# A hybrid decoder trunk in float32: the norm's per-token scale moves from the inputs of the projections to their outputs

## The diff under test

`XH` and `XL` are now made from `HT` times the gain alone, without the per-token scale `R`. The scale is multiplied on what comes out: on the gate's banks before the silu (`gate_scaled`), on the silu's result before it is multiplied with the up banks (`silu_scaled`), on `u` as its banks are emptied, twice on `V` (the product of two projections) and once on the convolution's result `T`. `V` lies in `S` and no longer in `R`, so `R` keeps the scale. All these multiplies are VectorE's; the emptying of `u`'s banks goes from ScalarE to VectorE. In `norm` the upper parts follow each add, the squares run 12 tiles behind, GpSimd makes the first six low parts, and TensorE's sums and spreads stand between the first products. At the start the transposes and the first products no longer wait for the scale.

```diff
+FIRST = 6
+LAG = 12
...
-        V = R
+        V = S
...
             def upper(k, i):
                 tb, c = divmod(i, DC)
-                act.wait_ge(xn_tmp, XN * k + i + 1)
-                act.activation(XH[:, c, cols(tb)], ring(i), ACT.Copy).then_inc(xn_hi, 1)
+                act.activation(XH[:, c, cols(tb)], HT[:, c, cols(tb)], ACT.Copy, scale=GAIN[:, k, c:c + 1]
+                               ).then_inc(xn_hi, 1)
...
             def lower(k, i):
                 tb, c = divmod(i, DC)
                 dve.wait_ge(xn_hi, XN * k + i + 1)
-                dve.tensor_tensor(XL[:, c, cols(tb)], ring(i), f(XH[:, c, cols(tb)]), ALU.subtract
-                                  ).then_inc(xn_low[1], 1)
+                dve.scalar_tensor_tensor(XL[:, c, cols(tb)], HT[:, c, cols(tb)], GAIN[:, k, c:c + 1],
+                                         f(XH[:, c, cols(tb)]), ALU.mult, ALU.subtract).then_inc(xn_low, 1)
...
+                for i in range(XN + LAG):                       # ScalarE, in norm
+                    if i < XN:
+                        act.wait_ge(down_free, TILES * d + i + 1)
+                        upper(k, i)
+                    if i >= LAG:
+                        squares(*divmod(i - LAG, DC))
...
+                for c in range(FIRST):                          # GpSimd, in norm
...
+                    pool.tensor_scalar(S[:, part], HT[:, c, 0:TW], GAIN[:, k, c:c + 1], None, ALU.mult
+                                       ).then_inc(xn_gain, 1)
...
+                    pool.tensor_tensor(XL[:, c, 0:TW], S[:, part], XH[:, c, 0:TW].bitcast(F32), ALU.subtract
+                                       ).then_inc(xn_low_first, 1)
...
-                        if tb > 0 and j == 4:                   # TensorE, last_down
-                            norm_sums(free, k, tb - 1)
-                        if tb == 1 and j == DC - 1:
-                            norm_spread(k, 0)
-                return {(0, 1, 5): lambda: norm_spread(k, 1), (0, 1, 6): lambda: norm_sums(free, k, 2),
-                        (1, 1, 2): lambda: norm_spread(k, 2)}
+                return {(0, 1, 7): lambda: norm_sums(d, k, 0), (1, 1, 2): lambda: norm_spread(k, 0),
+                        (1, 1, 5): lambda: norm_sums(d, k, 1), (2, 0, 1): lambda: norm_spread(k, 1),
+                        (2, 1, 0): lambda: norm_sums(d, k, 2), (2, 1, 7): lambda: norm_spread(k, 2)}
...
+                def gate_scaled(n, tb):                         # VectorE, ffn
...
+                    dve.tensor_tensor(T[:, cols(tb)], AB[0][tb][:, 0:TW], R[:, cols(tb)], ALU.mult
+                                      ).then_inc(banks_free[0], 1)
+
+                def silu_scaled(n, tb):
+                    dve.wait_ge(silu_done, 3 * n + (silus + tb + 1))
+                    dve.tensor_tensor(S[:, cols(tb)], S[:, cols(tb)], R[:, cols(tb)], ALU.mult).then_inc(gated, 1)
...
                     split_lo(2, n + (down - 1))
                     for tb in range(TB):
+                        gate_scaled(n, tb)
+                    for tb in range(TB):
                         add_block(n + (down - 1), tb, weights=(0, n + (wg + 1)) if tb == 1 else None)
+                        if tb == 0:
+                            for b in range(TB):
+                                silu_scaled(n, b)
                         mul(n, tb)
...
+                for n in range(2):                              # VectorE, each conv chunk
+                    dve.tensor_tensor(V[:, :], V[:, :], R[:, :], ALU.mult).then_inc(v_scaled, 1)
+                    dve.wait_ge(v_scaled, 2 * c + n + 1)
...
                 tap(T[:, SEQ:NT], buf[:, :, 0], 0)
+                dve.tensor_tensor(T[:, :], T[:, :], R[:, :], ALU.mult).then_inc(z_scaled, 1)
+                dve.wait_ge(z_scaled, c + 1)
```

More of the change, by code:

```diff
@@ L180, in hybrid_trunk @@
         HL = sb("HL", [P, 2, NT], F32R)
+        R = sb("R", [P, NT])
+        V = S
         st = ExitStack()
+        BRAW = sb("BRAW", [P, 2, GP, C16], F32, st)
+        st2 = ExitStack()
+        PAR = sb("PAR", [96, P], F32, st2)
+        st2.close()
         PROD = sb("PROD", [P, 2, GP, C16], F32, st)
@@ L268, in hybrid_trunk @@
         xn_hi = sem("xn_hi")
-        xn_low = [sem("xn_low_pool"), sem("xn_low_dve")]
-        xn_tmp = sem("xn_tmp")
+        xn_low = sem("xn_low")
+        xn_low_first = sem("xn_low_first")
+        xn_gain = sem("xn_gain")
+        silu_done = sem("silu_done")
+        gated = sem("gated")
+        v_scaled = sem("v_scaled")
+        z_scaled = sem("z_scaled")
         sq_done = sem("sq_done")
@@ L323, in cols, with normed @@
             return slice(tb * TW, (tb + 1) * TW)
-        def ring(i):
-            return (S, T)[i % 6 // 3][:, (i % 3) * TW:(i % 3 + 1) * TW]
+        def normed(k, tb):
+            return spread_free, min(3 * (tb + 1), S8 + 1) if k == 0 else S8 + 1 + TB * (k - 1) + tb + 1
         OB = [(AB[0][0], AB[0][1]), (AB[1][0], AB[1][1]), (AB[0][2], AB[1][2])]
@@ L358, in x_bank @@
             return AB[1][2], s - 1
-        def by_dve(i):
-            return i < 5 or i % 3 == 2
-        vector_blocks = sum(map(by_dve, range(XN)))
         def low_count(k, i):
[L368 to L376, removed]
+            if k == 0:
+                return xn_low, i + 1
+            if i < FIRST:
+                return xn_low_first, FIRST * (k - 1) + i + 1
+            return xn_low, XN + (XN - FIRST) * (k - 1) + i - FIRST + 1
         def take(eng, unit, bank=0):
@@ L448, in _ @@
             load_named(("u", 3))
-            wait_xn(sp, 1)
+            sp.wait_ge(acc_done, (DC - 1) * TB)
             for ri, name in enumerate(("state_ssm_re", "state_ssm_im")):
@@ L570, in down_tile @@
                     pe.wait_ge(par_free, 3)
+                elif isinstance(d, int) and d in (DOWNC, DOWN2) and tb == 0 and j < 2:
+                    pe.wait_ge(*normed(1 if d == DOWNC else 2, TB - 1))
                 elif isinstance(free, Unit):
@@ L636, in project_two, with norm_sums @@
                                 after[tb, group[-1], c]()
-            def norm_sums(free, k, tb):
-                pe.wait_ge(banks_free[free.slot], free.full(tb))
+            def norm_sums(d, k, tb):
+                if tb < 2:
+                    pe.wait_ge(down_free, last_tile(d))
+                else:
+                    pe.wait_ge(spread_free, S8 + 1 + TB * (k - 1) + tb - 1)
                 pe.wait_ge(acc_done, (DC - 1) * (TB * (k - 1) + tb + 1))
@@ L646, in norm_sums @@
                     at = tb * TW + q * QW
-                    last = pe.matmul(AB[1][tb][0:QW, TW + q:TW + q + 1], R[:, at:at + QW], ONES[:, 0:1],
+                    last = pe.matmul(DB[tb % 2][0:QW, TW + q:TW + q + 1], R[:, at:at + QW], ONES[:, 0:1],
                                      start=True, stop=True)
@@ L655, in norm_spread, with last_down @@
                     pe.wait_ge(diag_done, 4 * (TB * (k - 1) + tb) + q + 1)
-                    last = pe.matmul(AB[1][tb][:, q * QW:(q + 1) * QW], ONES[0:QW, :], R[0:QW, at:at + QW],
+                    last = pe.matmul(DB[tb % 2][:, q * QW:(q + 1) * QW], ONES[0:QW, :], R[0:QW, at:at + QW],
                                      start=True, stop=True)
                 last.then_inc(spread_full, 1)
-            def last_down(d, free, k):
+            def last_down(d, k):
                 down_start(d)
@@ L719, in x_next, with spreads_read @@
                     x_spread(s)
+            def spreads_read(n):
+                pe.wait_ge(spread_free, n)
             def parameters():
@@ L732, in parameters @@
                     last.then_inc(par_full, 1)
[L734 to L741, removed]
+            x_next((0, 1, 2), ())
+            ffn("1", DOWN1, 0, {(0, 0, 3): lambda: x_next((3,), (0,)), (0, 0, DC - 1): lambda: x_next((4,), (1,)),
+                                (0, 1, 3): lambda: x_next((5,), (2,)), (0, 1, DC - 1): lambda: x_next((), (3,)),
+                                (1, 0, 1): lambda: x_next((6,), (4,)), (1, 0, 4): lambda: x_next((7,), (5,)),
+                                (1, 0, 6): lambda: x_next((8,), ()), (1, 0, DC - 1): lambda: spreads_read(5), (1, 1, 1): lambda: x_next((), (6,)),
+                                (1, 1, 4): lambda: x_next((), (7,)), (1, 1, DC - 1): lambda: x_next((), (8,)),
+                                (2, 0, DC - 1): lambda: spreads_read(S8 + 1)}, parameters)
+            after = last_down(DOWN1 + NF - 1, 1)
             project_two((UNITS[("u", 0)], UNITS[("u", 1)]), (WEIGHTS[("u", 0)], WEIGHTS[("u", 1)]), 1, after)
@@ L898, in norm, with squares @@
             def norm(k, d, free_unit):
[L900 to L908, removed]
+                def squares(tb, c):
+                    i = DC * tb + c
+                    if i >= 3:
+                        block, q = divmod(i - 3, DC)
+                        act.wait_ge(acc_done, (DC - 1) * (TB * (k - 1) + block) + max(q, 1))
+                    act.activation(SQ[:, (i % 3) * TW:(i % 3 + 1) * TW], HT[:, c, cols(tb)], ACT.Square
```

(155 more changed lines are left out.)

17 lines of the change are left out of this document (1 added, 16 removed).

## The computation

```python
# 1024 prompt tokens and 8 decode tokens (1032 columns here), D_MODEL 1024, D_FF 2816, all float32
def rmsnorm(x, g):
    r = lax.rsqrt(jnp.mean(x * x, axis=-1, keepdims=True) + EPS)
    return x * r * g

def swiglu(x, w_gate, w_up, w_down):
    return (jax.nn.silu(x @ w_gate) * (x @ w_up)) @ w_down

def decoder_layer(x, ...):
    h = x + 0.5 * swiglu(rmsnorm(x, ffn1_norm), ffn1_w_gate, ffn1_w_up, ffn1_w_down)
    p = rmsnorm(h, mix_norm) @ w_in              # columns: u, x_conv, gate_b, gate_c, 512 each
    s_out = s5_mixer(u, ...)                     # diagonal state-space scan, gelu, sigmoid gate
    v = gate_c * x_conv                          # gated convolution over 3 tokens
    z = conv_w[0] * v[t-2] + conv_w[1] * v[t-1] + conv_w[2] * v[t]
    c_out = gate_b * z
    h = h + concatenate([s_out, c_out]) @ w_out
    h = h + 0.5 * swiglu(rmsnorm(h, ffn2_norm), ffn2_w_gate, ffn2_w_up, ffn2_w_down)
    return h                                     # then a last rmsnorm, and the new states
```

## Where the time went without the edit

| what | before |
|---|---|
| median of 3 runs | 1997.56 us (1995.38 to 1998.28) |
| span of the profiled execution | 1993.1 us |
| TensorE matmuls (PE) busy | 1904.5 us, 96% |
| VectorE (DVE) busy | 1121.4 us, 56% |
| ScalarE (ACT) busy | 436.9 us, 22% |
| GpSimd (POOL) busy | 327.9 us, 16% |

### One profiled run, no edit

How to read it: one execution, slowest core, us unless ns; L and a number is a source line. 1 busy time by engine, 2 the same in 40 slices (tenths; PEclk the granted TensorE clock), 3 DMA queues, 4 the chain that set the end, 5 groups by cost and what they waited for, 6 DMA issues and landing times.

```text
span 1993.1 us, 31625 instructions
## 1 busy us (share of the span) xinstructions
PE 1904.5 (96%) x12073; PEld 1879.7 (94%) x12073; DVE 1121.4 (56%) x2048; ACT 436.9 (22%) x767; POOL 327.9 (16%) x468
## 2 busy tenths in 40 slices
PE   6999999999999998898999888999999999999997
PEld 5999999999999998798999887999999999999996
DVE  6556454555555455713774677454545555555547
ACT  5321211111111112422111334112121111111113
POOL 3388200000000002403993014000000000000000
PEclk8999999999999998999999999999999999999998
DMA  4122211111111211153115320212121111111112
GB/s 147 40 64 80 63 32 61 33 49 46 38 57 32 63 42 54 45 84 88 43 38 112 100 74 0 64 33 64 32 63 32 61 34 48 47 36 58 32 53 86
DMA packets 142514, 110.97 MB, mean 56 GB/s; under 512 B 6210, under 2 KB 131714, under 8 KB 142324
## 3 DMA queue, kind: packets, MB, share of 16 engines
q1 hardware_dynamic: 141716, 106.94, 18.8%
q0 software_dynamic: 736, 3.19, 0.6%
HBM read 97.03 MB, written 13.09 MB: 55 GB/s over the span
## 4 chain that ended last, share of the span: by engine, by line
PE 47%; DVE 6%; SPq 2%; issue 1%; ACT 1%; POOL 1%; DMA 0%; DVEq 0%; POOLq 0%; ACTq 0%
PE bank L556 10%; PE bank L558 10%; PE bank L557 10%; PE bank_down L556 5%; PE bank_down L558 5%; PE bank_down L557 5%; DVE HT L1226 2%; DVE T L1465 1%; SPq L481 1%; DVE OUT L1540 1%; SPq L473 1%; POOL R L1609 0%; DVE WL L1212 0%; DVE HL L1217 0%; PE bank L811 0%
## 5 line engine op out<-in xcount | busy, mean ns | idle before, releaser
L1228 DVE SCALAR_TENSOR_TENSOR HT<-bank_down,HT 128x344 f32<-128x344 f32 x1036 | 533.5, 516 | 651.6 <-PE bank_down L558 651.3
L556 PE MATMUL bank<-XH,WH 128*128 128x344 f32 x2496 | 807.0, 323 | 29.5 <-DVE XL L1249 15.8
L558 PE MATMUL bank<-XH,WL 128*128 128x344 f32 x2496 | 800.7, 321 | 0.0
L557 PE MATMUL bank<-XL,WH 128*128 128x344 f32 x2496 | 800.6, 321 | 0.0
L556 PEld LDWEIGHTS bank<-XH,WH 128*128 128x128 f32 x2496 | 472.1, 189 | 38.5 <-issue 18.0
L558 PEld LDWEIGHTS bank<-XH,WL 128*128 128x128 f32 x2496 | 472.0, 189 | 0.0
L557 PEld LDWEIGHTS bank<-XL,WH 128*128 128x128 f32 x2496 | 471.9, 189 | 0.0
L556 PE MATMUL bank_down<-HH,WH 128*128 128x344 f32 x1178 | 380.5, 323 | 8.4 <-DVE HT L1226 4.8
L558 PE MATMUL bank_down<-HH,WL 128*128 128x344 f32 x1178 | 377.4, 320 | 0.0
L557 PE MATMUL bank_down<-HL,WH 128*128 128x344 f32 x1178 | 377.0, 320 | 0.0
L885 ACT ACTIVATE HH<-T 128x344 fp32r<-128x344 f32 x156 | 75.3, 491 | 930.3 <-DVE T L1308 883.6
(11 more groups left out here) (188 smaller groups left out, 1077.5 us busy)
## 6 DMA issues: line engine op xcount, KB each, us to landing
RAW<-in_ffn_w_gate SPq DMA_DIRECT2D x44, 512.0 KB, 5.7
RAW<-in_ffn_w_up SPq DMA_DIRECT2D x44, 512.0 KB, 6.7
RAW<-in_ffn_w_down SPq DMA_DIRECT2D x44, 512.0 KB, 3.7
RAW<-in_w_in SPq DMA_DIRECT2D x16, 512.0 KB, 4.1
X<-in_x_prompt SPq DMA_DIRECT2D x8, 512.0 KB, 8.4
RAW<-in_w_out SPq DMA_DIRECT2D x8, 512.0 KB, 3.5
out_y_prompt<-OUT SPq DMA_DIRECT2D x8, 512.0 KB, 2.6
ca_scratch<-CA POOLq DMA_DIRECT2D x1, 2304.0 KB, 7.9
```

Of the source, the lines that this page charges most:

```text
L556: pe.matmul(out, wh, xh, start=first, stop=False)
L557: pe.matmul(out, wh, xl, start=False, stop=False)
L558: return pe.matmul(out, wl, xh, start=False, stop=last)
L1228: ins = dve.scalar_tensor_tensor(ht, tile, scale, ht, ALU.mult, ALU.add)
```

## Measured

Run time went up by 1.5%.

| what | before | after |
|---|---|---|
| median, on the same chip | 1996.47 us (4 runs) | 2024.28 us (2020.56 to 2027.97, 4 runs) |
| ratio to before | 1 | 1.0151, 95% interval 1.0134 to 1.0167 |
| span of the profiled execution | 1993.1 us | 2023.9 us |
| TensorE matmuls busy | 1904.5 us | 1911.9 us |
| VectorE busy | 1121.4 us | 1230.0 us |

The change makes the kernel slower by some 30 us: the ratio gives 0.0151 of 1996 us, the two profiled executions lie 30.8 us apart, the medians of the table 27.8 us. These are TensorE's waits over the whole span of the kernel after, in the form of the earlier trace rows: what it waited for, total us, times, longest.

What follows compares the result with a forecast made beforehand. TensorE was taken to bound the kernel. Terms of -28 us (start and norms), +26 us (networks) and +8 us (convolution) sum to +6 us; with a little possible GpSimd stretching, the forecast was 2005 us, range 1986 to 2024 us.

Steps and rivals of the forecast that it cites:

- The pause in the networks: Between token blocks 0 and 1, three silu multiplies (1.36 us) exceed 0.70 us slack, stopping TensorE about 0.6 us in 42 slices: +26 us.
- The multiplies on the gate's banks: In the feed-forward networks, these multiplies stand where VectorE is idle and cost nothing.
- The convolution's passes: Three more passes per convolution chunk, about 1.36 us each, fully exposed where TensorE already waits for T and weights' low part: +8 us.
- The gain at the start and the norms: Ahead of the projections, TensorE's waits for XL and the sums in R (32.8 us) go, some 5 us stays: -28 us.
- The strongest way to the other side: In the networks, the pause at block 1 is absorbed: about 1978 us; chance of faster by over 0.2% was 0.28.

## Afterwards

### Why the prediction was right in its direction and wrong in its size

The main cause of the measured outcome: three silu multiplies on VectorE stand in a row between the last down add of token block 0 and the first of block 1. They delay the freeing of a down bank and hold TensorE up for 0.65 us in 42 slices of the two feed-forward networks, which is 27 of the 28.6 us that the networks lost. With the same three multiplies placed one to a block, the kernel took 2001.3 us instead of 2024.3 us (ratio to the kernel before 1.0034 instead of 1.0151). The forecast's sum was +6 us. It missed the measured loss of some 30 us by 16 us in the gain, by 6.5 us in the convolution and by 2.6 us in the networks.

- **The pause in the networks was forecast at +26 us** (0.70 us of slack against 1.36 us of work, 42 times). The mechanism was right and so, nearly, was the size: the networks took 28.6 us longer. It also moved as slack says: one multiply at the edge costs 0.05 us a slice, two 0.22, three 0.65.
- **The multiplies on the gate's banks were forecast to cost nothing.** With the silu multiplies apart they are still all there, and a slice takes 34.03 us against 33.98 us, so this held within 0.05 us a slice.
- **The convolution's passes were forecast at +8 us, and this term was sized too small.** It counted 4.1 us in the two chunks where TensorE already waited, and took the other two for free. The mixer lost 14.5 us. With the passes alone left out the kernel took 2009.8 us (ratio 1.0084, 13.4 us less), and the mixer 301.5 us instead of 318.4 us. By chunk 6.3, 5.0, 2.9 and 2.8 us came back: three chunks paid and not two, and the last 2.8 us are but for 0.3 us a stretch of lower granted clock (0.88 against 1.00). Each pass on `V` was also longer than the 1.36 us assumed (1574 ns on average); the pass on `T` was not (1364 ns). Two things blur the 14.5 us: a pause of TensorE that waits for a DMA and that differed by 2.5 us between the traces before and after for no reason in the change, and that stretch of lower clock.
- **The gain at the start and the norms was forecast at -28 us; this is the step that failed.** It was -12.0 us: 3.4 at the start, 3.4 at norm 1, 5.2 at norm 2. The forecast took three waits for gone (32.8 us: 24.9 for the low parts, 7.9 for the sums of squares) and left 5 us for the rest, but did not ask what TensorE would wait for next. The waits for the low parts did fall, from 24.9 to 4.1 us, which gives 20.8 us. The wait for the sums did not fall at all: 7.9 us stood before and after. And 9.3 us of new waits came, which leaves 11.5 us, close to the 12.0 measured. At norm 1 TensorE then waited 4.4 us for an emptied `u` bank, and at norm 2 4.9 us for the weights' low part. Both come from the order of the queues: ScalarE split the next weights only after the last spread of the scale, and VectorE's work stood behind that split. With the splits alone moved ahead of that spread, the kernel took 2010.5 us (ratio 1.0088), 12.6 us less, and both waits were gone; some 3 us of it, at norm 2, are TensorE's same matmuls at a higher granted clock (0.94 against 0.90). The sums on GpSimd were the smaller part: with six of its seven additions a block left out the kernel took 2019.6 us (ratio 1.0124), 5.4 us less, with an uncertainty of about 5 us.
- **The strongest way to the other side, that the pause is absorbed,** did not happen: 42 waits for the freeing of a down bank, 18.5 us, stand inside the networks. With the silu multiplies one to a block and the convolution's passes left out, the kernel took 1988.2 us, ratio 0.9972: even with a part of the scale missing the idea gained only about 0.3%. The two edits that only reorder work, the silu multiplies apart and the weights' splits first, would give 1.0151 - 0.0117 - 0.0063 = 0.9971 if their effects add up; this is an estimate from the measured ratios, and that combination was not run.

Why the start gained only 3.4 us was read from the traces, not tested. Its waits for the low parts fell from 7.4 us only to 4.1 us; those for the scale in `R` and for the transposes of the parameters grew from 1.1 to 2.3 us and from 1.7 to 3.0 us. Waits of 4.8 us for the first rows of `x` and of 4.4 us for VectorE's copies stand in both kernels and were no part of the forecast. The start's time also moves by itself: from 98.7 to 102.4 us over seven traces with the same code there.

### What to carry to other kernels

Work put on an engine that is half idle is free only if it fits the slack at its place: compare the length of the run of added operations with the time from the end of the operation that frees a buffer to the moment when the buffer is needed again, and spread the operations over the places that have slack. When a wait is removed, read what stands next in each in-order queue behind the thing removed; here a third of the expected gain (9.3 of 28 us) came back as waits for work that was ready but stood behind something else. In a chain that ends on the bottleneck's path, ask of every repetition whether an added link reaches the bottleneck, not only where a wait is seen already: here three of four did, and the forecast had counted two.

### What the runs showed of the hardware

VectorE's operations with two operands in SBUF slow down beside GpSimd's sums. These are the low parts at norm 1, on VectorE, first in the kernel after, where GpSimd adds squares at the same time, then with these additions left out:

```profile
812.81 11.62 DVE L1226 SCALAR_TENSOR_TENSOR XL<-HT,GAIN,XH 128x344 fp32r<-128x344 f32 x10
```

```profile
813.10 7.09 DVE L1226 SCALAR_TENSOR_TENSOR XL<-HT,GAIN,XH 128x344 fp32r<-128x344 f32 x13
```

One low part followed another every 1.16 us beside GpSimd and every 0.55 us without it. By the Trainium skill, SBUF — State Buffer, SBUF: two separate sides, VectorE with two SBUF inputs and a reading GpSimd instruction hold a shared pair of ports in turn, each for its whole instruction. The two rows agree in that VectorE is held up, at the pace of the additions (995 ns each on average in the kernel after). Their recorded times overlap all the same: 1.0 us for an addition and 0.55 us for a low part come to more than the 1.16 us in which one of each was done.

VectorE's operations on 344 float32 columns start closer together than they last: three multiplies began at 533.37 us and the operation behind them at 534.64 us, 0.42 us for each, where a single one is recorded with 0.51 us. Sums over a row of operations are taken from such merged rows, not from the mean of one.
